# A folded, half-bin Fourier transform in the Hyena branch of an eight-core trunk kernel

**Profile.** One profiled execution on the slowest core, in us unless ns is written; L12 is line 12 of the kernel. 1 busy time (PEld: TensorE's weight loads), 2 busy tenths in 40 slices (PEclk: granted clock), 3 DMA queues, 4 the chain that ended last, 5 costly groups with the idle time before them and its releaser, 6 DMA issues. The chain is left out here.

```text
span 1058.2 us, 16276 instructions; the slowest of 8 cores (1039.1 to 1058.2 us)
## 1 busy us (share of the span) xinstructions
PE 910.0 (86%) x5970; PEld 790.7 (75%) x5970; DVE 639.5 (60%) x1129; ACT 521.5 (49%) x1013; POOL 467.5 (44%) x329
## 2 busy tenths in 40 slices
PE   4587889799899999798998889889899679996795
PEld 1237878678788889688997889879878568775784
DVE  4745981863844434153753774946836748988586
ACT  5535854643656566233556737447366153332451
POOL 0344221240432517344442753925726225777592
PEclk9757989989999999899999999989989889998998
DMA  8946653643656535679562243322410345540571
GB/s 253 353 157 199 191 180 105 199 154 100 186 173 193 186 113 177 213 212 313 157 167 65 71 130 121 90 74 97 128 54 21 127 156 189 193 156 1 144 259 40
DMA packets 89596, 161.30 MB, mean 152 GB/s; under 512 B 9640, under 2 KB 53482, under 8 KB 88365
## 3 DMA queue, kind: packets, MB, share of 16 engines
q1 hardware_dynamic: 87790, 154.50, 46.1%
q0 software_dynamic: 1728, 5.77, 1.4%
HBM read 127.74 MB, written 32.51 MB: 151 GB/s over the span
## 5 line engine op out<-in xcount | busy, mean ns | idle before, releaser
L172 PE MATMUL pb<-uh,wh 128*128 128x260 f32 x768 | 227.5, 296 | 10.3 <-POOL ul L1320 6.8
L174 PE MATMUL pb<-uh,wl 128*128 128x260 f32 x768 | 221.5, 288 | 0.0
L173 PE MATMUL pb<-ul,wh 128*128 128x260 f32 x768 | 221.2, 288 | 0.0
L172 PE MATMUL pp<-uh,wh 128*128 128x256 f32 (+2 forms) x544 | 176.2, 324 | 14.4 <-DVE wl L953 11.1
L173 PE MATMUL pp<-ul,wh 128*128 128x256 f32 (+2 forms) x544 | 170.9, 314 | 0.0
L174 PE MATMUL pp<-uh,wl 128*128 128x256 f32 (+2 forms) x544 | 170.7, 314 | 0.0
L172 PEld LDWEIGHTS pb<-uh,wh 128*128 128x128 f32 x768 | 149.2, 194 | 15.3 <-DVE wl L1468 9.9
L173 PEld LDWEIGHTS pb<-ul,wh 128*128 128x128 f32 x768 | 150.0, 195 | 0.6 <-issue 0.2
L174 PEld LDWEIGHTS pb<-uh,wl 128*128 128x128 f32 x768 | 149.3, 194 | 0.0
L770 POOL TENSOR_TENSOR wl<-wide,wh 128x1024 fp32r<-128x1024 f32 x28 | 67.1, 2396 | 178.5 <-ACT wh L863 178.5
L1320 POOL TENSOR_TENSOR ul<-ur,uh 128x260 fp32r<-128x260 f32 x120 | 106.2, 909 | 83.9 <-ACT uh L1402 60.7
(11 more groups left out here) (276 smaller groups left out, 1958.6 us busy)
## 6 DMA issues: line engine op xcount, KB each, us to landing
wide<-in_w_in SPq DMA_DIRECT2D x58, 512.0 KB, 5.4
ur<-u_dram SPq DMA_DIRECT2D x60, 260.0 KB, 3.6
wm<-in_w_mod SPq DMA_DIRECT2D x8, 1024.0 KB, 11.0
wide<-in_x SPq DMA_DIRECT2D x16, 512.0 KB, 5.1
u_dram<-tok SPq DMA_DIRECT2D x32, 256.0 KB, 3.1
bm<-in_bias SPq DMA_DIRECT2D x8, 768.0 KB, 6.3
wide<-in_near SPq DMA_DIRECT2D x10, 512.0 KB, 7.0
wide<-in_lru_gate SPq DMA_DIRECT2D x8, 640.0 KB, 5.5
```

The lines of the kernel that those rows point to most:

```text
L172: pe.matmul(bank, wh, xh, start=first, stop=False)
L173: pe.matmul(bank, wh, xl, start=False, stop=False)
L174: return pe.matmul(bank, wl, xh, start=False, stop=last)
```

**Starting point.**

| what | value |
| --- | --- |
| time, median of 3 runs | 1057.67 us (1057.54 to 1059.07) |
| the profiled execution's own time | 1060.09 us |
| span of its slowest core (core 2) | 1058.2 us |
| spans of all cores | 1039.1 to 1058.2 us |
| TensorE busy | 910.0 us (86%) |
| VectorE busy | 639.5 us (60%) |
| ScalarE busy | 521.5 us (49%) |
| GpSimd busy | 467.5 us (44%) |
| mean granted TensorE clock, slowest core | 0.927 of full |

**Computes.**

```python
def long_conv_bidir(u, h_fwd, h_bwd):
    length = u.shape[1]
    kern = jnp.concatenate([h_fwd, jnp.zeros_like(h_fwd[:1]), jnp.flip(h_bwd[1:], 0)], 0)
    u_f = jnp.fft.rfft(u.astype(jnp.float32), n=2 * length, axis=1)
    k_f = jnp.fft.rfft(kern, n=2 * length, axis=0)
    return jnp.fft.irfft(u_f * k_f[None], n=2 * length, axis=1)[:, :length]

def hyena_mix(z, conv_w, conv_b, h_fwd, h_bwd, d_skip):
    z = dwconv_centred(z, conv_w, conv_b)
    x0, x1, v = jnp.split(z, 3, axis=-1)
    w = x1 * v
    y = long_conv_bidir(w, h_fwd, h_bwd).astype(w.dtype) + d_skip * w
    return x0 * y
```

**Modification.** Four things change together.

1. The transform uses frequencies at half bins, (k + 1/2), and phases centred in the block. Positions n and 255 - n of a block then share their cosines, and their sines up to sign, so a block of 256 rows is folded into a sum and a difference of 128 rows each, and each half of the spectrum needs only one of them. The separate rows for frequency zero and the highest one, and the sign vector that combined two neighbouring lag blocks, are gone: the two neighbours meet in one accumulation of a bank.
2. The lags are folded in the first stage on GpSimd before they are stored; the tokens in the projection stage, on GpSimd, before the turns.
3. The products `x1 * v` are made on VectorE behind each pair of convolved tiles, no longer on GpSimd; in the spectral stage the subtraction of the imaginary products is on VectorE.
4. In the projection stage's list, the two turns of a block stand ahead of tiles 5 and 6 of the following block, not 2 and 3, and the loads of the recurrence's convolved tokens at places 9 and 10 of 16, not 11 and 13.

```diff
-                        if o in (11, 13) and t + 1 < NB:
-                            ORDER.append(("load", (t + 1, o // 2 - 5)))
-                        if j in (2, 3) and q > NCH:
-                            ORDER.append(("turn", 2 * (q - NCH - 1) + j - 2))
+                        if o in (9, 10) and t + 1 < NB:
+                            ORDER.append(("load", (t + 1, o - 9)))
+                        if j in (5, 6) and q > NCH:
+                            ORDER.append(("turn", 2 * (q - NCH - 1) + j - 5))
...
-                            g.tensor_tensor(wx[:, q % 2, j // 2, :], cb[:, (i - 1) % 4, :], cb[:, i % 4, :], ALU.mult).then_inc(prd_done, 1)
+                        elif what == "tile" and n[0] >= NCH and n[1] == NW - 1:
+                            n = n[0] - NCH
+                            pool.wait_ge(prd_done, NB * (n + 1))
+                            after(pool, wt_mm, 2 * n)
+                            first, second = wx[:, 0, :, 0:P], wx[:, 0, :, CO - 1:P - 1:-1]
+                            g.tensor_tensor(wx[:, 1, :, 0:P], first, second, ALU.add).then_inc(fold_done, 1)
+                            g.tensor_tensor(wx[:, 1, :, P:CO], first, second, ALU.subtract).then_inc(fold_done, 1)
...
+                            if q >= NCH and j % 2:
+                                if q == NCH:
+                                    dve.wait_ge(row_in[0], 96)
+
+                                after(dve, fold_done, 2 * (q - NCH))
+                                dve.wait_ge(conv_done, i + 1)
+                                v.tensor_tensor(wx[:, 0, j // 2, :], cb[:, (i - 1) % 4, :], o, ALU.mult).then_inc(prd_done, 1)
```

The first stage on GpSimd:

```diff
-                    for s in range(NFT):
-                        f = lag_tile(s)
-                        pool.wait_ge(filt_done, s + 1)
-                        if f % 2 == 0 and f < NFT - 2:
-                            st(g.tensor_tensor(filt[0:1, s % FRING, :], filt[0:1, s % FRING, :], skip[:, f // 2, :], ALU.add))
-                        pool.dma_start(filt_dram[f], filt[:, s % FRING, :]).then_inc(filt_out[s % FRING], 16)
+                    for o in range(NLAG):
+                        s, z = block_tiles(o)
+                        f = lag_block(o)
+                        one, two, total = filt[:, s % FRING, :], filt[:, z % FRING, :], arg[:, o % 2 * 512:o % 2 * 512 + 512]
+                        pool.wait_ge(filt_done, z + 1)
+                        if f < NLAG - 1:
+                            st(g.tensor_tensor(one[0:1, :], one[0:1, :], skip[:, f, :], ALU.add))
+                        after(pool, sum_out[o % 2], 16 * (o // 2))
+                        g.tensor_tensor(total, one, two, ALU.add).then_inc(fold_sum, 1)
+                        pool.wait_ge(fold_sum, o + 1)
+                        pool.dma_start(filt_dram[2 * f], total).then_inc(sum_out[o % 2], 16)
+                        g.tensor_tensor(two, one, two, ALU.subtract).then_inc(fold_done, 1)
+                        pool.wait_ge(fold_done, o + 1)
+                        pool.dma_start(filt_dram[2 * f + 1], two).then_inc(filt_out[z % FRING], 16)
```

The spectral stage:

```diff
-            FILTER_ROWS = (R0, R1, A0, B0, I1)
+            FILTER_ROWS = [((0, 0), (1, 4)), ((0, 1), (1, 5)), ((1, 2), (0, 6)), ((1, 3), (0, 7))]
...
-            ORDER = [("filter", 0)]
+            ORDER = []
             for j in range(NCORES):
-                ORDER += [("filter", j + 1), ("tokens", j)]
+                ORDER += [("filter", j), ("tokens", j)]
...
-                            pe.wait_ge(gl_done, 2 * g + 2)
-                            for m, row in enumerate(FILTER_ROWS):
+                            pe.wait_ge(gl_done, 2 * g + 4)
+                            for m, parts in enumerate(FILTER_ROWS):
...
-                                for i in range(2):
-                                    s = (2 * g + i) % 4
-                                    mm = three(pe, pg[:, n % 4, :], table(tabh, i, row), table(tabl, i, row), gh[:, s, :], gl[:, s, :], i == 0, i == 1)
+                                for i, (half, row) in enumerate(parts):
+                                    s = (2 * (g + i) + half) % GR
+                                    mm = three(pe, pg[:, n % 4, :], table(tabh, row), table(tabl, row), gh[:, s, :], gl[:, s, :], i == 0, i == 1)
...
-                            for m, row in enumerate((R0, R1, I0, I1)):
-                                for i in range(2):
-                                    mm = three(pe, pw[:, m, :], table(tabh, i, row), table(tabl, i, row), th_[:, j % 2, i, :], tl_[:, j % 2, i, :],
-                                               i == 0, i == 1)
+                            for m in range(4):
+                                mm = three(pe, pw[:, m, :], table(tabh, m), table(tabl, m), th_[:, j % 2, m // 2, :], tl_[:, j % 2, m // 2, :], True, True)
...
-                                v.scalar_tensor_tensor(o, pg[:, n % 4, :], sign[:, 0:1], o, ALU.mult, ALU.add).then_inc(spec_done, 1)
...
-                            v.tensor_tensor(p[3][:, 0, :], imag[:, 0, :], f[:, H_A0, :], ALU.mult).then_inc(prod_done, 1)
-                            v.tensor_tensor(p[3][:, 1, :], imag[:, 1, :], f[:, 1, :], ALU.mult).then_inc(prod_done, 1)
+                            v.tensor_tensor(p[3], imag, f[:, REAL, :], ALU.mult).then_inc(prod_done, 1)
+                            dve.wait_ge(prod_done, NPR * j + 2)
+                            if j == 0:
+                                v.tensor_tensor(yr, p[0], p[1], ALU.subtract).then_inc(yr_done, 1)
+                            else:
+                                v.tensor_tensor(p[0], p[0], p[1], ALU.subtract).then_inc(minus_done, 1)
...
-                                st(g.tensor_tensor(yr, yr, p[0], ALU.add))
-                                g.tensor_tensor(yr, yr, p[1], ALU.subtract).then_inc(yr_done, 1)
+                            g.tensor_tensor(yr, yr, p[0], ALU.add).then_inc(yr_done, 1)
```

More of the change, by code:

```diff
@@ L55 @@
 NFT = LAGS // P
+FOLDS = NLAG // 2
 LHALF = LAGS // 2
@@ L68, in shape_constants @@
     f = {}
-    lag = np.concatenate([OWN * (core - g) + np.arange(OWN) for g in range(NLAG)])
+    mirrored = np.concatenate([np.arange(P), np.arange(OWN - 1, P - 1, -1)])
+    lag = [OWN * (core - g) + mirrored for g in range(NLAG)]
+    lag = np.concatenate(lag[:FOLDS] + [lag[-1][:P]] + lag[FOLDS:-1] + [lag[-1][P:]])
     t = np.abs(lag) / np.float32(L)
@@ L76, in shape_constants @@
     f["deltas"] = np.abs(np.linspace(math.log(1e-2) / 0.3, math.log(1e-2) / 1.5, 512))[None]
-    n = np.arange(OWN)
-    fr = np.arange(OWN)
-    th = 2 * np.pi * np.outer(n, fr) / NPT
+    w = 2 * np.pi * (np.arange(OWN) + 0.5) / NPT
+    alternating = (-1.0) ** np.arange(OWN)
+    th = np.outer(np.arange(P) - (OWN - 1) / 2, w)
     re, im = np.cos(th), -np.sin(th)
[L83 to L94, removed]
+    f["dft"] = np.stack([re, im, -alternating * im, alternating * re], 1).reshape(P, 8, P)
+    th = np.outer(w, np.arange(OWN) - (OWN - 1))
+    inv = np.concatenate([np.cos(th), -np.sin(th)], 0) * 2 / NPT
     f["idft"] = inv.reshape(4, P, OWN).transpose(1, 0, 2)
-    f["sign"] = ((-1.0) ** np.arange(P))[:, None]
     f["halo"] = np.tile([[float(core > 0), float(core < NCORES - 1)]], (P, 1))
@@ L330, in build_trunk @@
             filt_out = early_sems(" ".join(f"filt_out{s}" for s in range(FRING)))
+            sum_out = early_sems("sum_out0 sum_out1")
+            fold_sum, fold_done = early_sems("fold_sum fold_done")
             (silu_done, sp_exp, pre_mm, arg_done, sines_ready, hid_done, mod_mm, mod_done, mod_ready,
@@ L344, in lag_tile, with block_tiles, lag_block @@
                 return s // 2 + PAIR * (s % 2)
+            def block_tiles(o):
+                return (16, 17) if o == 2 * FOLDS else (4 * (o // 2) + o % 2, 4 * (o // 2) + o % 2 + 2)
+            def lag_block(o):
+                return NLAG - 1 if o == 2 * FOLDS else o // 2 + FOLDS * (o % 2)
+            HALF = {block_tiles(o)[h]: (o, h) for o in range(NLAG) for h in range(2)}
+            SECOND = [[o for o in range(NLAG) if block_tiles(o)[1] % FRING == r] for r in range(FRING)]
             def window(s):
@@ L454, in _ @@
                     st = pool_steps.on(pool)
-                    for s in range(NFT):
-                        f = lag_tile(s)
-                        pool.wait_ge(filt_done, s + 1)
-                        if f % 2 == 0 and f < NFT - 2:
-                            st(g.tensor_tensor(filt[0:1, s % FRING, :], filt[0:1, s % FRING, :], skip[:, f // 2, :], ALU.add))
-                        pool.dma_start(filt_dram[f], filt[:, s % FRING, :]).then_inc(filt_out[s % FRING], 16)
-                    for s in range(FRING):
-                        pool.wait_ge(filt_out[s], 16 * len(range(s, NFT, FRING)))
+                    pool.wait_ge(hid_done, 6)
+                    for o in range(NLAG):
[12 more added lines that the diff above has]
+                        pool.dma_start(filt_dram[2 * f + 1], two).then_inc(filt_out[z % FRING], 16)
```

(79 more changed lines are left out.)

43 lines of the change are left out of this document (16 added, 27 removed).

**Outcome.** New time over old: 1.0407, so slower.

The changed kernel is slower. Two runs took 1101.19 and 1102.64 us against 1058.37 us for the kernel before (median of 4, 1057.54 to 1061.21): a ratio of 1.0407, 95% interval 1.037 to 1.0443.

The account below looks back on a forecast made before the run. The prediction took TensorE to set the spectral stage's pace before the change and VectorE after it. It summed 1057.7 - 28 (spectral) - 15 (projection) + 4 (first stage's tail and last fold) to about 1018 us, range 1003 to 1033.

Parts of the forecast that it names:

- Projection stage: Products moved to VectorE, turns three tiles later and earlier loads give back about 15 of 27 us of TensorE waits.
- First stage: GpSimd gains 18 adds; the stage's tail, which holds the next stage, grows by about 3 us.
- Spectral stage: Matmuls fall from 462 to 288, VectorE becomes the limit, eight blocks at about 10 us: some 83 of 111 us, 28 saved.
- The fold before the last turns: End of the projection stage: the fold ahead of the last two turns adds about 1 us.
- The rest: From the last token block's products to the end: the forecast's sum has no term for it.
- The way to a slower kernel that was named: Spectral stage: TensorE at half clock, 15.6 us a block, stage some 15 us longer, kernel near 1077 us; chance of slower 0.03.

**Why the prediction was wrong.**

The forecast was 1018 us, 40 us faster; the changed kernel took 1101 to 1103 us, 43 us slower. The main cause is the new place of the turns (the transposes of the product `w` on TensorE) in the projection stage: there the second turn of a block waits until VectorE, held by long operations, has freed the one bank that both turns use. With the turns put back alone, the kernel took 1062.8 us, a ratio of 1.0062 instead of 1.0407; with them moved alone, the old kernel became 3.2% slower.

- **Projection stage, 15 us of gain forecast, 36 us of loss measured: the step that failed.** The forecast saw TensorE wait 16.4 us at the turns for GpSimd's products and took a later turn to be a turn whose operands are ready. They were, though 6.3 of the 16.4 us belonged to the last turns, which did not move. But a turn also needs its bank free, and the bank is freed by a low part on VectorE. It did not ask what stands on VectorE at the new place: in every other block two scans of 4.41 us each with their tail, in the others the decay's operations. TensorE's wait for that low part rose from 1.5 to 58.4 us, in pieces of 9.7 to 13.2 us behind the scans and 4.0 to 4.6 behind the decay; with the turns put back it was 3.6 us. The forecast also counted the 10.5 us that ended at no shown releaser as one to be won by loading earlier; the kernel before with only the turns moved lost most of it with its loads where they were (15.3 to 3.8 us from the first to the last tile). In the changed kernel with the turns put back it was 3.7 us, but a wait for ScalarE at the same products rose from 2.5 to 11.1 us, and all the waits together came to 29.6 us against 29.3 before. No run had the earlier loads alone.
- **First stage, 3 us of loss forecast, 17 us measured: the term was mis-sized.** The forecast charged only a tail behind the last tile. Each of the nine blocks of lags now costs GpSimd 5.6 us, the last one 4.3 (a skip add, but for the last, and two folds at 1.26 us each, and the issue of two stores at 0.56 us with 0.3 us ahead of each), one behind the other from 41.0 to 93.8 us, and this chain ends 11 us after VectorE's last filter tile, which it had itself held up by some 7.5 us. With the folds made on 32 of 512 channels the next stage began 17.3 us earlier.
- **Spectral stage, 28 us of gain forecast, 17 us measured.** The fall of the matmuls from 462 to 288 was right, and so was about 10 us a block: blocks without a stall followed each other at 9.1 to 11.5 us. VectorE set the pace for the most part, as forecast, but in three of the blocks its products still waited for TensorE's, 7.9 us in all. What was missing is one stall of 9.3 us at token block 2, where ScalarE and VectorE reach the inverse table only behind lag tiles that are still being loaded. With the turns put back and the table's parts made three and four blocks later the stage took 85.9 us in the slowest core (82.4 to 87.3 over all), near the forecast's 83.
- **The fold before the last turns, 1 us forecast:** from the last convolved tile to the first filter product 15.3 us instead of 13.5, so 1.8 us. Right in size.
- **The rest, put at nothing:** from the last token block's products to the end 99.8 us instead of 94.6. Of these 5.2 us, 3.6 are TensorE's wait for GpSimd's low part of the last stage's first weights (4.19 us instead of 0.57). No run was spent on it.
- **The way to a slower kernel that was named, TensorE at half its clock through the spectral stage, was not it.** The granted clock there fell from 0.98 to 0.88, between its two levels of 1.2 and 2.4 GHz and nearer the upper, and TensorE was busy 76 of 95 us. The stage still became shorter.

The total adds up: 17.1 - 1.4 + 36.4 + 1.8 - 16.6 + 5.2 = 42.5 us.

**What to carry to other kernels.**

An instruction moved in a list that all engines of such a kernel share moves on every engine: before moving one later, look on each engine for what it now stands behind, above all a long scan ahead of the one short operation that frees a bank. A wait that a trace puts down to an operand says nothing of the next wait at the same instruction; list every condition of it (operand, bank, buffer) and find each one's maker at the new place. When work is given to an engine that was mostly idle in a stage, multiply its chain per block by the number of blocks before calling it a tail.

**What the runs showed of the hardware.**

- GpSimd's adds here took their time by the width of the operand and not by its number of partitions: one on 1x512 took 1.26 us (median of 8), on 128x512 1.27 us, and on 128x32 0.25 us.
- VectorE's low part of a 512-wide lag tile took 0.68 us alone and up to 2.89 us while GpSimd worked, 1.57 us on average, while its products with one operand in PSUM stayed at 1.21 us throughout. The Trainium skill ("SBUF — State Buffer", "SBUF: two separate sides") says that a VectorE operation with two SBUF inputs and a GpSimd operation that reads SBUF exclude each other for a whole instruction. The trace agrees with it in these durations; which instruction held the other was not singled out.
- With the turns put back, the TensorE of the slowest core (6) was busy 44.00 of 44 us from 1008 to 1052 us, and yet its granted clock there was 0.81, between the levels of 1.2 and 2.4 GHz; a closing matmul of 512 columns took 433 ns and not 389. In the slowest cores of the kernel before, of the changed one and of the one with the table's parts made later, the same part had 1.00. The lower clock went by pairs of cores: a 256-column matmul of the last stage's branch products took 304 ns (median) in cores 2, 3, 6 and 7 of that run and 283 in the other four, and with the turns put back in every other block 304 in cores 0 and 1 alone. The Trainium skill ("TensorE: Matmul & The Clock Gate", "Part 1: The HAM clock gate") describes a limit at 13/16 of the full clock, for a whole die, once three of its cores run dense matmuls. The 0.81 fits that figure; the whole die does not fit these two runs, in which cores of one die differed. Why these runs met the lower clock and the others did not is open.
